# The first stage of a two-layer encoder kernel: v from unnormed x, and the normed input by DMA transposes

### What does this kernel compute?

```python
def rms_norm(x, g):
    xf = x.astype(jnp.float32)
    y = xf * lax.rsqrt(jnp.mean(xf * xf, axis=-1, keepdims=True) + EPS)
    return (y * g.astype(jnp.float32)).astype(x.dtype)

# layer 0
h = rms_norm(x, norm_0)
z = h @ w_in_0                                  # 1024 -> 5120
a_u, a_v, a_gate, b_x, b_gate = split(z)
u = gelu(a_u)
v = rms_norm(gelu(a_v), g_v)                    # chunks of 128 tokens, 4 groups
mixed = einsum('hij,bcjhd->bcihd', w_s, v) + b_s
ya = u * mixed * silu(a_gate)
yb = multiscale_pool(b_x, w_g, scale) * silu(b_gate)   # windows 2, 4, 8, 16
x = x + concat(ya, yb) @ w_out_0
# layer 1: rms_norm, q/k/v/gate projection, rotary, windowed attention with a sink,
# gate, output projection, residual; then a last rms_norm
```

### What does the change do?

v of tiles 0 to 5 is computed from x times the norm's gain, without the factor of each token; the factor comes later, as the `scale` of Gelu, with the tokens on partitions. These six tiles are loaded feature-major, one by one (XF). HT of all 18 tiles is made otherwise: a token-major tile (XA) is squared and summed by ScalarE (tiles 6 to 17), VectorE multiplies it with factor and gain into H0, and a DMA transpose writes it into HT, in the order TOK. The factor is taken by GpSimd's power, and no longer by Ln and Exp. WV comes in 4 loads instead of 8, issued at once. XF adds 3 MB of loads, G0B (the gain, broadcast) 0.5 MB.

```diff
+NF = 6
+TOK = (6, 7, 8, 9, 0, 10, 1, 11, 2, 12, 3, 13, 4, 14, 5, 15, 16, 17)
+V_ORDER = [('n', 0), ('v', 0, 0), ('v', 1, 0), ('v', 2, 0), ('v', 3, 0), ('n', 1), ('v', 4, 0), ('n', 2),
+           ('v', 0, 1), ('v', 1, 1), ('v', 2, 1), ('v', 3, 1), ('v', 5, 0), ('n', 3), ('v', 4, 1), ('v', 5, 1)]
+for _t in range(NF, 18):
+    V_ORDER += [('v', _t, 0), ('v', _t, 1)] + ([('n', 4)] if _t == 12 else [])
+N_TILES = ((0, 1), (2, 3), (4,), (5,))
...
     def sp_program(sp):
-        for i in range(4):
-            x_chunk(0, i, 2 * i, 2 * i + 2)
+        def x_feature(t):
+            sp.e.dma_start(out=XF[t][:], in_=d_xf[t]).then_inc(x_in[t], 16)
+        def x_token(n):
+            sp.e.dma_start(out=XA[n % 6][:], in_=d_xk[TOK[n]]).then_inc(x_in[n % 6], 16)
+        x_feature(0)
+        x_feature(1)
         sp.e.dma_start(out=COLS[:], in_=d_cols[:, :, :]).then_inc(c_cols, 16)
         sp.wait_ge(w_v[1], 16)
-        for i in range(2):
-            x_chunk(1, i, 4 * i, 4 * i + 4)
+        for t in range(2, NF):
+            x_feature(t)
+        sp.e.dma_start(out=G0B[:], in_=d_g0[:, :]).then_inc(c_g0, 16)
+        for n in range(6):
+            sp.wait_ge(sq_done, n + 1)
+            sp.wait_ge(xg_done, n + 1)
+            x_token(n)
...
-        for c in (2, 3, 4):
-            sp.wait_ge(h_done, 8 * (c - 1))
-            for i in range(2):
-                x_chunk(c, i, 4 * i, 4 * i + 4)
+        for n in range(18):
+            t = TOK[n]
+            sp.wait_ge(h0_done, n + 1)
+            sp.e.dma_start_transpose(out=HT[:, :, t * 128:(t + 1) * 128], in_=H0[n % 4][:, :]).then_inc(
+                ht0_in[n % 4], 16)
+            if n + 6 < 18:
+                x_token(n + 6)
...
     # GpSimd
-        pool.wait_ge(x_in[0][1], 16)
         for i in range(4):
-            pool.e.dma_start(out=WV[:, 0, 2 * i:2 * i + 2, :], ...)
-        pool.wait_ge(x_in[1][0], 16)
-        for i in range(4):
-            pool.e.dma_start(out=WV[:, 1, 2 * i:2 * i + 2, :], ...)
+            h, k = i // 2, 4 * (i % 2)
+            pool.e.dma_start(out=WV[:, h, k:k + 4, :], in_=d_wv[:, h, k:k + 4, :]).then_inc(w_v[i], 16)
...
+        for t in range(6, 18):
+            if t == 9:
+                for b in range(4):
+                    uga(b)
...
     # ScalarE
+        def square_x(t):
+            n = TOK.index(t)
+            act.wait_ge(x_in[n % 6], 16 * (n // 6 + 2))
+            act.wait_ge(x0_sum, t - NF)
+            act.e.activation(out=JX[:], in_=XA[n % 6][:], func=AF.Square, scale=1.0 / 32,
+                             accum_out=MS0[:, t:t + 1]).then_inc(x0_sum, 1)
+        def gelu(t, nb):
             act.wait_ge(pe_grp, N['v', t, nb])
-            act.e.activation(out=VB[:, t, nb * 512:(nb + 1) * 512], in_=bank('v', t, nb),
-                             func=AF.Gelu_apprx_tanh).then_inc(v_gelu, 1)
+            if t < NF:
+                act.wait_ge(r_rstd, (1, 1, 2, 2, 3, 4)[t])
+            act.e.activation(out=VB[:, t, nb * 512:(nb + 1) * 512], in_=bank('v', t, nb), func=AF.Gelu_apprx_tanh,
+                             scale=MS0[:, t:t + 1] if t < NF else 1.0).then_inc(v_gelu, 1)
...
+        for t in range(7, 18):
+            gelu(t, 0)
+            gelu(t, 1)
+            square_v(t - 1)
+            if t + 4 < 18:
+                square_x(t + 4)
...
     # VectorE
+        def x_gained(t):
+            dve.e.tensor_tensor(out=XG[t][:], in0=XF[t][:],
+                                in1=COLS[:, 0:1, :].rearrange("p o k -> p k o").broadcast_to([128, 8, 128]),
+                                op=ALU.mult).then_inc(xg_done, 1)
+        def h0(n):
+            t = TOK[n]
+            dve.wait_ge(x_in[n % 6], 16 * (n // 6 + 2))
...
+            if n > 3:
+                dve.wait_ge(ht0_in[n % 4], 16 * (n // 4))
+            dve.e.scalar_tensor_tensor(out=H0[n % 4][:], in0=XA[n % 6][:], scalar=MS0[:, t:t + 1], in1=G0B[:],
+                                       op0=ALU.mult, op1=ALU.mult).then_inc(h0_done, 1)
...
     # TensorE
+        def v_some(p, t, nb, k0, k1):
+            if t < NF:
+                pe.wait_ge(xg_done, t + 1)
+            else:
+                pe.wait_ge(*h0_in(t))
+            for kc in range(k0, k1):
+                pe.wait_ge(w_v[2 * nb + kc // 4], 16)
+                x = XG[t][:, kc, :] if t < NF else HT[:, kc, t * 128:(t + 1) * 128]
+                m = pe.e.matmul(p, x, WV[:, nb, kc, :], start=kc == 0, stop=kc == 7)
+            if k1 == 8:
+                m.then_inc(pe_grp, 1)
...
+        for t in range(NF, 18):
             v_part(t, 0)
-        v_part(0, 1)
-        v_part(1, 1)
-        sums(2)
-        for t in TILES[1]:
             v_part(t, 1)
```

More of the change, by code:

```diff
@@ L82, in r2 @@
         G.add([4 + next(ring) % 2], *name)
[L85 to L88, removed]
-    for t in TILES[1]:
[L90 to L95, removed]
-    for c in (2, 3, 4):
[L97 to L101, removed]
+    for name in V_ORDER:
+        r8(*name)
     for b in range(8):
@@ L206, in din @@
         return nc.dram_tensor(name, list(shape), F32, kind="ExternalInput").ap()
-    d_xt = din("xt", [128, 8 * NTOK])
+    d_xf = din("xf", [NF, 128, 8, 128])
+    d_g0 = din("g0_bc", [128, 1024])
     d_xh = din("xh", [128, 8, 16])
@@ L266, in build @@
     MS2 = at("MS2", [128, 17], F32, C0 + 1184)
-    RS = [at(f"RS{i}", [128, 512], F32, C0 + 1056 + 2048 * i) for i in range(2)]
+    MS0 = at("MS0", [128, 18], F32, C0 + 3104)
+    RSH = at("RSH", [128, 16], F32, C0 + 3200)
     BBC = at("BBC", [128, 4, 128], F32, C0 + 5152)
@@ L279, in build @@
     WX = at("WX", [128, 8, 1024], BF16, P3)
-    SQ = [at(f"SQ{i}", [128, 8, 512], BF16, P3 + 8192 * i) for i in range(2)]
+    SQ = [at(f"SQ{i}", [128, 8, 128], BF16, P3 + 2048 * i) for i in range(NF)]
+    XF = [at(f"XF{i}", [128, 8, 128], F32, 37120 + 4096 * i) for i in range(6)]
+    XA = [at(f"XA{i}", [128, D], F32, 37120 + 4096 * i) for i in range(6)]
+    XG = [at(f"XG{i}", [128, 8, 128], BF16, 61696 + 2048 * i) for i in range(NF)]
     Z = P3 + 16384
-    XC = [at(f"XC{i}", [128, 8, 512], F32, Z + 16384 * i) for i in range(2)]
+    H0 = [at(f"H0{i}", [128, D], BF16, (P3 + 12288, P3 + 14336, Z + 12288, Z + 14336)[i]) for i in range(4)]
+    G0B = at("G0B", [128, D], F32, Z + 8192)
+    JX = at("JX", [128, D], BF16, Z + 39680)
     XH = at("XH", [128, 8, 16], F32, Z + 36864)
@@ L329, in sem @@
         return nc.alloc_semaphore(name=name)
-    x_in = [[sem(f"x_in{c}_{i}") for i in range(4 if c == 0 else 2)] for c in range(5)]
+    x_in = [sem(f"x_in{i}") for i in range(6)]
+    c_g0 = sem("c_g0")
     c_xh, c_cols, c_bbc, c_edge, c_wst, c_mk, c_sink = (
         sem(n) for n in ("c_xh", "c_cols", "c_bbc", "c_edge", "c_wst", "c_mk", "c_sink"))
-    w_v = [sem(f"w_v{i}") for i in range(8)]
+    w_v = [sem(f"w_v{i}") for i in range(4)]
+    ht0_in = [sem(f"ht0_in{i}") for i in range(4)]
     w_uga = [sem(f"w_uga{i}") for i in range(4)]
@@ L357, in build @@
         sem(n) for n in ("ones_set", "eps_set", "mhalf_set", "gvh_done", "bsw_done", "esk_exp", "esk_done", "vv_ones"))
-    sq_act, sq_dve = sem("sq_act"), sem("sq_dve")
-    n_ln = sem("n_ln")
-    rs_done, h_done = sem("rs_done"), sem("h_done")
+    sq_done, sqh_done, xg_done, hh_done = sem("sq_done"), sem("sqh_done"), sem("xg_done"), sem("hh_done")
+    r_mean, r_rstd = sem("r_mean"), sem("r_rstd")
+    x0_sum, x0_mean, x0_rstd, h0_done = sem("x0_sum"), sem("x0_mean"), sem("x0_rstd"), sem("h0_done")
     v_gelu, v_sum, v_mean, v_rstd, ws_done = (sem(n) for n in ("v_gelu", "v_sum", "v_mean", "v_rstd", "ws_done"))
@@ L378, in build @@
         sem(n) for n in ("x2_done", "x2_sum", "x2_mean", "x2_rstd", "of_done"))
-    frees = {'n': n_ln, 'v': v_gelu, 'u': u_gelu, 'g': g_done, 's': m_done, 'x': bx_done, 'y': sgf_done,
+    frees = {'n': r_mean, 'v': v_gelu, 'u': u_gelu, 'g': g_done, 's': m_done, 'x': bx_done, 'y': sgf_done,
              'o': x1_done, 'kv': vv_done, 'kr': rmul_done, 'rq': rmul_done, 'kn': kn_done,
@@ L413, in ht_n, with h0_in @@
         return 16 * (t // 2 + 1)
+    def h0_in(t):
+        n = TOK.index(t)
+        return ht0_in[n % 4], 16 * (n // 4 + 1)
     def sp_program(sp):
-        def x_chunk(c, i, k0, k1):
-            w = CH[c][1]
-            sp.e.dma_start(out=XC[c % 2][:, k0:k1, 0:w], in_=chunk_in(c)[:, k0:k1, :]).then_inc(x_in[c][i], 16)
-        for i in range(4):
-            x_chunk(0, i, 2 * i, 2 * i + 2)
+        def x_feature(t):
[4 more added lines that the diff above has]
+        x_feature(1)
         sp.e.dma_start(out=COLS[:], in_=d_cols[:, :, :]).then_inc(c_cols, 16)
         sp.wait_ge(w_v[1], 16)
-        for i in range(2):
-            x_chunk(1, i, 4 * i, 4 * i + 4)
+        for t in range(2, NF):
[5 more added lines that the diff above has]
+            x_token(n)
+        sp.e.dma_start(out=BBC[:], in_=d_bbc[:, :, :]).then_inc(c_bbc, 16)
         sp.e.dma_start(out=XH[:], in_=d_xh[:, :, :]).then_inc(c_xh, 16)
-        sp.e.dma_start(out=BBC[:], in_=d_bbc[:, :, :]).then_inc(c_bbc, 16)
```

(263 more changed lines are left out.)

7 lines of the change are left out of this document (removed).

### Where does the old version spend its time?

How to read it: one execution, slowest core, us unless ns; L and a number is a source line. 1 busy time by engine, 2 the same in 40 slices (tenths; PEclk the granted TensorE clock), 3 DMA queues, 4 the chain that set the end, 5 groups by cost and what they waited for, 6 DMA issues and landing times.

```text
span 767.2 us, 13988 instructions; the slowest of 8 cores (760.5 to 767.6 us)
## 1 busy us (share of the span) xinstructions
PE 727.0 (95%) x4872; PEld 378.6 (49%) x4872; DVE 431.7 (56%) x613; ACT 338.0 (44%) x486; POOL 312.2 (41%) x310
## 2 busy tenths in 40 slices
PE   3598999999999999999999999999999999999985
PEld 1143455555565554555444444575655555555542
DVE  2435525555565799999233433323557577577585
ACT  1379863333342534434111111234556556565673
POOL 1114434444333556676410111145553464464344
PEclk9699999999999999999999999999999999999998
DMA  7952608111000991110897677369811432532333
GB/s 139 262 148 111 109 1 138 28 29 29 1 2 1 140 161 15 15 15 1 215 255 232 186 217 199 97 110 165 222 43 42 125 93 88 125 111 70 111 112 137
DMA packets 57972, 82.39 MB, mean 107 GB/s; under 512 B 37680, under 2 KB 41392, under 8 KB 55856
## 3 DMA queue, kind: packets, MB, share of 16 engines
q1 hardware_dynamic: 51280, 58.60, 25.8%
q0 software_dynamic: 6624, 22.91, 18.7%
HBM read 78.97 MB, written 16.78 MB: 125 GB/s over the span
## 4 chain that ended last, share of the span: by engine, by line
PE 80%; DMA 6%; DVE 5%; issue 4%; ACT 4%; POOL 0%; DVEq 0%; SPq 0%; POOLq 0%; ACTq 0%
PE ps L1291 33%; PE ps L1357 8%; PE ps L1353 8%; PE ps L1384 6%; PE ps L1400 6%; PE ps L1266 5%; PE ps L1392 5%; PE ps L1434 3%; DMA WQ<-w_q 2%; DVE HT L952 2%; PE ps L1448 2%; DMA XC<-xt 2%; ACT PR L848 1%; DMA WV<-w_v 1%; PE ps L1316 1%
## 5 line engine op out<-in xcount | busy, mean ns | idle before, releaser
L1291 PE MATMUL ps<-HT,UGA 128*128 128x512 bf16 (+1 forms) x640 | 130.6, 358 | 0.0
L848 ACT ACTIVATE PR<-ps 128x2048 bf16<-128x2048 f32 x48 | 90.1, 1877 | 59.0 <-PE ps L1434 59.0
L585 POOL TENSOR_TENSOR YB<-YB,SGF 128x512 bf16<-128x512 bf16 (+1 forms) x40 | 70.6, 1787 | 44.2 <-DVE YB L1061 29.7
L1291 PEld LDWEIGHTS ps<-HT,UGA 128*128 128x128 bf16 x640 | 61.0, 98 | 54.4
L562 POOL TENSOR_TENSOR M<-M,UC 128x512 f32<-128x512 f32 (+1 forms) x40 | 53.9, 1347 | 82.1 <-DVE M L1018 78.7
L1266 PE MATMUL ps<-WV,HT 128*128 128x512 bf16 x288 | 70.9, 397 | 10.2 <-DVE HT L952 9.0
L650 POOL TENSOR_TENSOR Y<-ON,SG 128x512 bf16<-128x512 f32 x28 | 38.1, 1359 | 88.0 <-DVE ON L1123 88.0
L1357 PE MATMUL ps<-WO,YB 128*128 128x512 bf16 x288 | 68.0, 379 | 0.0
L1353 PE MATMUL ps<-WO,YA 128*128 128x512 bf16 x288 | 68.0, 379 | 0.0
L824 ACT ACTIVATE JUNKO<-XT 128x1024 bf16<-128x1024 f32 x18 | 19.0, 1057 | 105.0 <-DVE XT L1071 105.0
L1291 PE MATMUL ps<-HT,WX 128*128 128x512 bf16 (+1 forms) x320 | 63.5, 358 | 0.0
(11 more groups left out here) (128 smaller groups left out, 1110.5 us busy)
## 6 DMA issues: line engine op xcount, KB each, us to landing
XT<-x_tok SPq DMA_DIRECT2D x18, 512.0 KB, 4.6
XC<-xt SPq DMA_DIRECT2D x8, 1024.0 KB, 10.6
x_kept<-XT SPq DMA_DIRECT2D x16, 512.0 KB, 4.6
XR<-x_kept SPq DMA_DIRECT2D x15, 512.0 KB, 4.1
out<-XR SPq DMA_DIRECT2D x15, 512.0 KB, 2.6
UGA<-w_uga POOLq DMA_DIRECT2D x8, 512.0 KB, 7.6
WO<-w_o POOLq DMA_DIRECT2D x8, 512.0 KB, 22.5
WV<-w_v POOLq DMA_DIRECT2D x8, 256.0 KB, 11.3
```

The lines of the kernel that those rows point to most:

```text
L585: pool.e.tensor_tensor(out=y, in0=y, in1=SGF[n % 3][:, 0:w], op=ALU.mult).then_inc(yb_done, 1)
L848: act.e.activation(out=PR[i % 2][:, j, :, :].rearrange("p h q -> p (h q)"), in_=PS[:, 0:4, :].rearrange("p b n -> p (b n)"), func=AF.Exp, ...
L1291: m = pe.e.matmul(p[:, 0:size], w(kc), HT[:, kc, n0:n0 + size], start=kc == 0, stop=kc == 7)
```

### How long did it take before?

| | before |
|---|---|
| time, median of 3 runs | 775.54 us (774.19 to 776.73) |
| the profiled execution | 769.8 us |
| its span, slowest core shown on the page | 767.2 us (cores: 760.5 to 767.6) |
| PE busy | 727.0 us, 95% |
| DVE / ACT / POOL busy | 431.7 / 338.0 / 312.2 us |
| mean granted TensorE clock | 0.985 to 0.990 |
| HBM read / written | 78.97 / 16.78 MB |

### Did it help?

Change in run time: +1.8%.

The changed kernel takes 789.72 us (median; 787.66 to 791.94) against 776.13 us for the kernel before on the same chip: a ratio of 1.0178, 95% interval 1.0136 to 1.0220: it is slower, and whether by more than 2% is left open. In some executions the cores of one die or of both ran a part of the span at a lower clock, so the ratios use the other executions alone and the medians all, except for two experiments of which two executions and one are left and given as such; in the profiled executions of these two the lower clock shows only behind the first 120 us (0.89 against 1.00), so their marks stand.

What follows compares the result with a forecast made beforehand. Supply was taken to bound the stage until 105 us. First transpose near 38 us plus 53 us gives 91; tile 17 adds 3.5, interference 5: u stage near 100 us, 5 us earlier, so 770.5 us, range 755 to 787.

Steps and rivals of the forecast that it cites:

- Its rival: Before the u stage: transposes and UGA, WG, x loads queue up, last transpose lands near 109 us, kernel 783 us; slower 0.35.
- The stage is bound by supply until 105 us.: v stage: TensorE waits for x until 26 us, then the norm; 288 matmuls are only 64 us of work.
- TensorE's first matmul near 10 us, the last of tiles 0 to 5 near 38 to 40 us.: Start of v: with the norm out of the way, tiles 0 to 5 run from near 10 to 38 to 40 us.
- First transpose landed near 38 us.: HT in the v stage: if the first transpose lands near 38 us, the last lands 53 us later, near 91 us.
- A transpose costs 2.2 us of all engines, a pair with its load 3.5 us.: DMA in the v stage: 2.2 us a transpose, 3.5 us with its x load, against TensorE's 3.54 us a tile.
- Interference from WG and UGA loads, 5 us.: End of the v stage: WG and UGA loads delay the u stage's start by an estimated 5 us.
- What follows keeps its length.: From the u stage on: the work is PE-bound and takes as long as before.
- ScalarE keeps up.: ScalarE in the v stage: it loses table switches, gains a square per tile, and is expected to keep up.

### Why was the prediction wrong?

It forecast 770.5 us (755 to 787) and a gain of 5 us; the kernel became 13.6 us slower, at 789.72 us. Its rival, that transposes and the UGA, WG and x loads queue up behind one another on full engines, is what happened, but it gave 783 us and so too small a loss.

**The main cause.** In the new stage TensorE depends on DMA transposes for every tile from 6 on, and the four UGA loads of the next stage (its weights) are issued in the middle of it, at 75 us. They take 12 us of all 16 DMA engines (61% of the stretch from 76 to 96 us on core 0), and in that stretch three transposes are done where seven are when these loads are out of the way. TensorE then waits for HT, the normed input, for 11.5 to 14.4 us on the eight cores. In the kernel before, the same loads were issued at 79.7 us and did no such harm: the DMA share was 0.01 from 70 to 80 us and 0.82 from 80 to 90 us. With the UGA loads alone moved behind tile 15 of v, v ended at 106.6 us instead of 117.9 us, so this collision is 11.3 us of the 14.8 us by which the stage became longer. The time did not fall with it (ratio 1.0172 instead of 1.0178), because the next stage then waited 4.7 to 6.3 us for its first UGA load and one core had it begin at 116.9 us. With the first UGA load put near 49 us, the other three behind v of tile 16, and the first transpose some 7 us earlier, the next stage began at 103.4 us (before: 103.1) and the kernel took 0.9986 of the kernel before (interval 0.9969 to 1.0003). Of this repair the earlier transposes are 3.3 us. The Trainium skill, "DMA: Bandwidth & Descriptors", "Issuing engines are not separate DMA queues", says that transfers issued by SyncE and GpSimd run on the same 16 engines and interleave; the trace agrees, with queue 0 at 61.0% and queue 1 at 46.6% of the same 20 us.

**Step by step.**

- *The stage is bound by supply until 105 us.* Only its first part was. From 40 to 105 us TensorE of core 0 was busy for 62.3 of 65 us in the kernel before, 6.0 of them with sums of squares for the norm. So from 40 us on there was little to win but these sums, and a new stage that waits there loses at once.
- *TensorE's first matmul near 10 us, the last of tiles 0 to 5 near 38 to 40 us.* They came at 12.5 us and 50.7 us on core 0. The tiles 2 to 5 were asked for only when the second WV load had landed (15.1 us), on engines that were already full, and TensorE, idle for 6.6 us before the third tile, then ran its next 16 matmuls at half clock (6.37 us, granted clock 0.50 between 25 and 30 us). The lead over the kernel before was still 6 us at 60 us.
- *First transpose landed near 38 us.* It was issued at 47.3 us on core 0. ScalarE squared the first token-major tile only at 43.5 us, behind the Gelu of tile 4, which waited for a factor until 42.9 us; VectorE had the factors ahead of H0 in the same way. DMA was at 0.47 and 0.30 between 40 and 50 us, so this time was lost to the queue. But with the first transpose 7 to 8 us earlier and nothing else changed the next stage began only 0.8 us earlier, since UGA still stood in the way, and the kernel even took 1.0256 of the kernel before, since one or two cores fell far behind; with UGA out of the way the same move gave 3.3 us. This miss is a part of the loss, not its main cause.
- *A transpose costs 2.2 us of all engines, a pair with its load 3.5 us.* It was sized too high: with six pairs of load and transpose left out queue 1 spent 16.1 us less, 2.7 us a pair, which leaves 1.4 us for a transpose if a load is 1.3 us; spread over all 18 tiles the transposes come to 2.0 us each by the same price of a load. The two estimates differ, and the runs do not say which is nearer. That the price is one of transposition was an assumption made silently; with the transposes replaced by plain copies with the same 256-byte pieces, queue 1 took 65.1 us instead of 68.6 us and the next stage began at the same time.
- *Interference from WG and UGA loads, 5 us.* This is the term that failed. The loads were in the sum of the rival, but the forecast charged them by a guess: queue 0 took 61% of 20 us for the UGA loads, 12 us, and with them out of the way v ended 11 us earlier. A term of 12 us there, and a first transpose 9 us later, turn the forecast 5 us of gain into a loss of 11 us, of the 14.8 us measured. That this comes near is partly luck, for the pairs were sized too high by 0.2 to 0.8 us each, and the lower clock after long waits was not in the sum. How the rest divides stays open.
- *What follows keeps its length.* It did: from the first product of the next stage to the end it was 660 to 663 us before, and 660 to 662 us on cores 0 to 3 after.
- *ScalarE keeps up.* From 50 to 65 us it was busy 14.7 of 15 us, and its order set when H0 of the tiles 8 and 9 could be made; so it held back a part of the stage, before DMA did.

**Why there was no gain even when the collision was gone.** In the repaired order, queue 1 and queue 0 took 64.8% and 19.4% of the first 110 us on core 0, 93 us; in the kernel before, the DMA shares of the stretches from 0 to 110 us add up to 61 us. The stage had been bound by the chain of loads and norm at its start, and by TensorE from 40 us on. After the change, even repaired, TensorE waits between 60 and 86 us, 3.9 to 6.8 us for HT and 2.2 to 3.7 us for an operand that VectorE makes behind the normed tiles; after that the last five tiles of v run without a wait. The DMA work that was added is x loaded twice for six tiles (3 MB) and 18 tiles written to HT through DMA. With the six duplicated tiles left out (their HT copied by VectorE, without the factor of each token) and UGA still in its place the next stage began 8.6 us earlier (ratio 1.0083 instead of 1.0178). Six tiles not duplicated and the UGA loads moved, both in one kernel, were not tried, so whether that would be a gain is not shown.

### What carries over to other kernels?

When a stage is moved from compute engines to DMA, add up what every queue asks of the engines until the stage's last tile, with the prefetches of the next stage in it, and compare with the time the stage may take. A prefetch that was harmless because the engines were idle becomes the critical load when the stage needs them: here it helped to issue one block of it early, and the rest when the last transfers of the stage were under way. Moving it only late is not enough, for the first block is then waited for (4.7 to 6.3 us here).

### What did the runs show of the hardware?

- DMA transposes of 128x1024 bf16 cost the engines about as much as plain SBUF copies of the same tile in 256-byte pieces (68.6 against 65.1 us of queue 1 for the whole stage, 0.2 us a tile).
- On core 0 the cast loads took engine time from the transposes and plain loads beside them, and did not visibly make them dearer: from 76 to 96 us queue 1 spent 9.3 us of all engines on 2.32 MB, 4.0 us per MB, and with the UGA loads moved late 17.6 us on 4.21 MB, 4.2 us per MB (with more transposes among them). The low GB/s of such rows (183 from 80 to 90 us) are in part a matter of counting, as a cast load stands in them with its bfloat16 bytes.
- With the transposes earlier, one core of eight did pay more: from 80 to 120 us queue 1 of core 3 spent 29.0 us on 2.99 MB, 9.7 us per MB. Why is open.
- After TensorE of core 0 had been idle for 6.6, 3.6 and 11.5 us in the changed kernel, its granted clock was at or near one half (1.2 of 2.4 GHz; 0.50, 0.53 and 0.58 in rows of 5 us): the next 16 matmuls took 6.37, 6.21 and 5.88 us instead of 3.61 us. That adds 2.3 to 2.8 us to such a wait.
- The Trainium skill, "DMA: Bandwidth & Descriptors", "Why small descriptors are slow (HBM only)", says that copies within SBUF do not suffer from small pieces. Here a tile of 256 KB copied within SBUF in pieces of 256 bytes took an estimated 1.8 us of all engines (65.1 us less 33.5 us for 13.5 MB of large loads at 1.3 us per 512 KB, over 18), against 0.65 us for the same bytes at the rate of the large loads. So these copies were dear, and the measurement decides for this shape; that the size of the pieces is the reason is not shown, as no run made the copy in larger pieces.
